# A one-layer hybrid decoder step: the front cut into small pieces, sample turns in another order, and the first norm's weight multiplied onto the raw projection weights by GpSimd

## What was changed

The broadcast of `norm1` over the rows' columns goes: a row tile is now multiplied by its rstd alone (`tensor_scalar`), and GpSimd multiplies each raw weight tile in place by `norm1` per input channel (`weigh_z`, 17 units, 0 and 1 in two halves between the rstds of the front, the rest at fixed places of its order); ScalarE's rounding waits for that. The first loads are in another order. The products of unit 0 are cut into pieces that stand between the transposes of row tiles 5 to 8, and the bias tables' products stand between the transposes of tiles 0 to 3. In the sample attention two key turns of job 1 stand ahead of the "vc" turns, the output turn of the first group comes one job later, and that of the second after the first prompt scores.

```diff
 EARLY_CP = 2
+ZG = [2, 4] + [m + 3 for m in range(2, NU)]
 
...
     keys = [("pe", 0), ("pe", 1)] + [("cp", b, kv) for b in range(NB) for kv in range(2)]
+    keys += [("kp", 1, b) for b in range(2)]
     keys += [("vc", x) for x in range(3)]
...
         if j + 2 < NSJ and SJOBS[j + 2][1] > 0:
-            keys += [("kp", j + 2, b) for b in range(4)]
+            keys += [("kp", j + 2, b) for b in range(2 if j + 2 == 1 else 0, 4)]
         if j >= 0:
             keys += [("P", j, k) for k in range(len(s_groups(j)))]
-            if j == 3:
+            if j == 4:
                 keys.append(("o", 0))
...
         newcols = at("newcols", [P, 4, TS], 226048)
+        gain1 = at("gain1", [P, KD], 54528)
         ystd = ysq[:, 0, :]
...
             load_x(xa[0], 0).then_inc(s["x_in0"], 16)
+            sp.dma_start(cpk[:, 0:P], A["c_pack"][:, 0:P]).then_inc(s["const_in"], 16)
+            for i in range(1, 4):
+                load_x(xa[i], i).then_inc(s[f"x_in{i}"], 16)
             sp.dma_start(distt, A["c_dist"]).then_inc(s["table_in"], 16)
             sp.dma_start(rbias[0:32, :], A["rel_bias"]).then_inc(s["table_in"], 16)
-            sp.dma_start(cpk[:, 0:P], A["c_pack"][:, 0:P]).then_inc(s["const_in"], 16)
-            sp.dma_start(gB[:, :], A["norm1"].to_broadcast([P, D])).then_inc(s["gain_in"], 16)
-            for i in range(1, 4):
-                load_x(xa[i], i).then_inc(s[f"x_in{i}"], 16)
+            with nc.allow_non_contiguous_dma(reason="per-channel gain"):
+                sp.dma_start(gain1[:, :], A["norm1"][0].rearrange("(k p) -> p k", p=P)).then_inc(s["gain_in"], 16)
             load_z(0)
...
 
-            def tables():
-
-                pe.wait_ge(s["table_in"], 16 * 2)
-                pe.wait_ge(s["prep"], 1)
-                pe.matmul(bank[0][0:NH, 0:BAND], rbias, distt[:, ND:ND + BAND], start=True, stop=True).then_inc(s["table_mm"], 1)
-                for c in range(CMPN):
+            def tables(part):
+
+                if part == 0:
+                    pe.wait_ge(s["table_in"], 16 * 2)
+                    pe.wait_ge(s["prep"], 1)
+                    pe.matmul(bank[3][0:NH, 0:BAND], rbias, distt[:, ND:ND + BAND], start=True, stop=True
+                              ).then_inc(s["table_mm"], 1)
+                    return
+                for c in range(5 * part - 5, 5 * part):
                     at = -(CBLK - 1) - STRIDE * (c - 8) - DLO
-                    mm = pe.matmul(bank[1][:, NH * c:NH * c + NH], distt[:, at:at + P], rbias, start=True, stop=True)
-                mm.then_inc(s["table_mm"], 1)
+                    mm = pe.matmul(bank[2][:, NH * c:NH * c + NH], distt[:, at:at + P], rbias,
+                                   start=True, stop=True)
+                if part == 3:
+                    mm.then_inc(s["table_mm"], 1)
 
...
 
-            def z_chunk(m, n):
+            def z_part(m, n, ks):
+
                 c0, w = chunks[n]
-                if n == 0 and m == U_V + 1:
-                    pe.wait_ge(s["std_done"], 1)
-                for k in range(KD):
+                for k in ks:
                     for wt, mv in ((zH, xH), (zH, xL), (zL, xH)):
...
                                        start=(k == 0 and wt is zH and mv is xH), stop=(k == KD - 1 and wt is zL))
-                mm.then_inc(s["z_mm"], 1)
-
+                if ks[-1] == KD - 1:
+                    mm.then_inc(s["z_mm"], 1)
+
+            def z_chunk(m, n):
+                if n == 0 and m == U_V + 1:
+                    pe.wait_ge(s["std_done"], 1)
+                if n == 0 and m == 1:
+                    pe.wait_ge(s["table_ev"], 1)
+                z_part(m, n, range(KD))
+
+            FIRST = {5: ((0, 0, 4),), 6: ((0, 4, 8),), 7: ((1, 0, 3),), 8: ((1, 3, 8), (2, 0, 8))}
 
             def z_between(i):
-                for n, after in ((0, 4), (1, 7), (2, 8)):
-                    if i == after:
-                        if n == 0:
-                            pe.wait_ge(s["fvec_ev"], 1)
-                            pe.wait_ge(s["zL_done"], 1)
-                        elif n == 1:
-                            pe.wait_ge(s["table_ev"], 1)
+                if i < 4:
+                    tables(i)
+                for n, k0, k1 in FIRST.get(i, ()):
+                    if n == k0 == 0:
+                        pe.wait_ge(s["zL_done"], 1)
+                    if k0 == 0:
                         pe.wait_ge(s["evac_xa"], 3 * n + 3)
                         pe.wait_ge(s["evac_xd"], 3 * n + 3)
-                        z_chunk(0, n)
-
-            tables()
+                    if n == 2:
+                        pe.wait_ge(s["table_ev"], 2)
+                    z_part(0, n, range(k0, k1))
+
             pe.wait_ge(s["const_in"], 16)
...
             mm.then_inc(s["gate_mm"], 1)
+            def turn_keys(j, b):
+
+                turn(("kp", j, b), [(P * x, P, page_slot(2 * SJOBS[j][0] + SJOBS[j][1] - 1, b)[:, x, 0:P]) for x in range(NPG)])
+
+            pe.wait_ge(s["page_in0"], 256)
+            for b in range(2):
+                turn_keys(1, b)
             pe.wait_ge(s["cmp_ev"], 2)
...
                     for b in range(5):
-                        if b < 4:
-                            turn(("kp", j, b), [(P * x, P, page_slot(pj, b)[:, x, 0:P]) for x in range(NPG)])
+                        if (2 if j == 1 else 0) <= b < 4:
+                            turn_keys(j, b)
                         if b >= 1:
...
                     pend.append((j, k))
-                if j == 3:
+                if j == 4:
                     turn_out(0)
             values(*pend.pop())
-            turn_out(1)
 
...
             pe.wait_ge(s["tri_in"], 16)
-            for _, _, jobs, tiles in steps():
+            for q, r, jobs, tiles in steps():
                 for job in jobs:
                     p_score(*job)
+                if q == r == 0:
+                    turn_out(1)
                 for n, x in tiles:
...
 
-                sc_.wait_ge(s[f"z_in{m % 3}"], 32 * (m // 3 + 1))
+                sc_.wait_ge(s["zg_done"], ZG[m])
                 if m >= 2:
...
                 evac_x(i)
-                if i in (2, 6):
-                    round_z(0 if i == 2 else 1)
+                if i in (3, 6):
+                    round_z(0 if i == 3 else 1)
             for m in range(NU):
...
             sc_.wait_ge(s["late_zero"], 4)
+            def drain_key(j, b_):
+                kb = KUNIT[("kp", j, b_)]
+                if kb >= 2:
+                    sc_.wait_ge(s["keys_used"], kb - 1)
+                drain(("kp", j, b_), [(kpT[kb % 2], lambda b: b)])
+
+            for b_ in range(2):
+                drain_key(1, b_)
             drain(("vc", 0), [(vcBD[HD * g:HD * g + NCMP, HD * g:HD * g + HD], lambda b, g=g: b[0:NCMP, HD * g:HD * g + HD])
...
                 drain(("vc", 1 + G), [(vctok[:, 1 + G, :], lambda b: b[:, 0:P])])
-
-            def drain_keys(j):
-                for b_ in range(4):
-                    kb = KUNIT[("kp", j, b_)]
-                    if kb >= 2:
-                        sc_.wait_ge(s["keys_used"], kb - 1)
-                    drain(("kp", j, b_), [(kpT[kb % 2], lambda b: b)])
 
...
                 if j + 2 < NSJ and SJOBS[j + 2][1] > 0:
-                    drain_keys(j + 2)
+                    for b_ in range(2 if j + 2 == 1 else 0, 4):
+                        drain_key(j + 2, b_)
                 if j < 0:
...
                         expo(j + 1)
-                if j == 3:
+                if j == 4:
                     drain_out(0)
...
                 dve.wait_ge(s["table_mm"], 1)
-                dve.tensor_scalar(fvec, bank[0][0:NH, 0:BAND], -1.0, None, ALU.mult).then_inc(s["fvec_ev"], 1)
+                dve.tensor_scalar(fvec, bank[3][0:NH, 0:BAND], -1.0, None, ALU.mult).then_inc(s["table_ev"], 1)
                 dve.wait_ge(s["table_mm"], 2)
-                dve.tensor_copy(ctab[:, :, :], bank[1][:, 0:CMPN * NH].rearrange("p (c h) -> p h c", h=NH)
+                dve.tensor_copy(ctab[:, :, :], bank[2][:, 0:CMPN * NH].rearrange("p (c h) -> p h c", h=NH)
                                 ).then_inc(s["table_ev"], 1)
...
                         dve.wait_ge(s[rs_], base + i + 1)
-                        if i == 0:
-                            dve.wait_ge(s[gain], 16)
                         free(i)
-                        dve.scalar_tensor_tensor(out=outs[i % len(outs)][0:n, :], in0=xs(i)[0:n, :], scalar=rstd[0:n, i:i + 1],
-                                                 in1=gB[0:n, :], op0=ALU.mult, op1=ALU.mult).then_inc(s[xn_], 1)
+                        dve.tensor_scalar(outs[i % len(outs)][0:n, :], xs(i)[0:n, :], rstd[0:n, i:i + 1], None, ALU.mult
+                                          ).then_inc(s[xn_], 1)
                     between(i)
...
                  "gain_in", 0, lambda i: dve.wait_ge(s["turn_x"], i - 1) if i >= 2 else None,
-                 lambda i: tables() if i == 2 else rest_z(0) if i == 4 else rest_z(1) if i == 8 else None)
```

(29 more changed lines are left out.)

## The program it belongs to

```python
def rmsnorm(x, g):
    y = x * lax.rsqrt(jnp.mean(x * x, axis=-1, keepdims=True) + EPS)
    return y * g

def project(h, w_in):                       # h = rmsnorm(x, norm1)
    z = h @ w_in                            # 1024 -> 2072 columns
    glu = z[..., :CONV_W] * sigmoid(z[..., CONV_W:OFF_POOL])
    u = z[..., OFF_POOL:OFF_Q]              # pooling group
    q, kv, gates = ...                      # attention inputs

conv_o = silu(layernorm(depthwise_conv31(glu) + b))
pool_o = (trailing means of u over 2/4/8/16 positions - u) @ w_pool * scale
nsa_o  = gates[0] * o_cmp + gates[1] * o_slc + gates[2] * o_win
x = x + concat(conv_o, pool_o, nsa_o) @ w_out
x = x + (silu(gate) * up) @ w_down          # of rmsnorm(x, norm2) @ w_gu
y = rmsnorm(x, final_norm)
```

## Where the time went without the edit

| | |
|---|---|
| time, median of 3 runs | 1495.32 us (1494.06 to 1495.93) |
| profiled execution: its own time, its span | 1494.79 us, 1493.0 us |
| TensorE (PE) busy | 1434.3 us, 96% |
| VectorE (DVE) busy | 765.7 us, 51% |
| ScalarE (ACT) busy | 488.9 us, 33% |
| GpSimd (POOL) busy | 461.2 us, 31% |
| chain that ended last | PE 89%, DVE 5%, ACT 3%, issue 2%, DMA 1% |
| granted TensorE clock, mean | 0.992 of full |

### One profiled run, no edit

One profiled execution on the slowest core, in us unless ns is written; L12 is line 12 of the kernel. 1 busy time (PEld: TensorE's weight loads), 2 busy tenths in 40 slices (PEclk: granted clock), 3 DMA queues, 4 the chain that ended last, 5 costly groups with the idle time before them and its releaser, 6 DMA issues.

```text
span 1493.0 us, 23048 instructions
## 1 busy us (share of the span) xinstructions
PE 1434.3 (96%) x9191; PEld 1363.1 (91%) x9191; DVE 765.7 (51%) x1283; ACT 488.9 (33%) x984; POOL 461.2 (31%) x455
## 2 busy tenths in 40 slices
PE   6999999988999999999999999999999999999996
PEld 6999988657987787899999999999999999999996
DVE  5489934226878777522424343524253344435257
ACT  5122124236777678422312111211121122112123
POOL 1103301566988889344120101010100101010105
PEclk9999999999999999999999999999999999999999
DMA  8731114943111110233110211202020202111112
GB/s 204 184 77 43 46 32 130 304 106 85 44 29 29 29 30 15 58 87 86 57 32 25 64 41 45 65 25 75 11 75 18 71 22 64 38 52 57 29 50 117
DMA packets 165819, 99.05 MB, mean 66 GB/s; under 512 B 35650, under 2 KB 160537, under 8 KB 165633
## 3 DMA queue, kind: packets, MB, share of 16 engines
q1 hardware_dynamic: 163217, 88.71, 21.4%
q0 software_dynamic: 2496, 8.88, 2.3%
HBM read 78.33 MB, written 13.19 MB: 61 GB/s over the span
## 4 chain that ended last, share of the span: by engine, by line
PE 89%; DVE 5%; ACT 3%; issue 2%; DMA 1%; POOL 0%; POOLq 0%; DVEq 0%; SPq 0%; ACTq 0%
PE psA L1113 16%; PE psB L1113 16%; PE psC L1113 16%; PE psC L763 5%; PE psA L814 4%; PE psB L814 4%; PE psC L814 4%; PE psA L1143 2%; PE psB L1143 2%; PE psC L1143 2%; PE psD L1083 1%; PE psD L1084 1%; PE psD L763 1%; DVE ybuf L1736 1%; PE psB L1060 1%
## 5 line engine op out<-in xcount | busy, mean ns | idle before, releaser
L2287 POOL TENSOR_TENSOR hid<-hid,rstdB 128x352 f32<-128x352 f32 x66 | 74.8, 1165 | 627.7 <-ACT hid L1573 627.7
L1506 ACT CAST wH<-wraw 128x1024 fp32r<-128x1024 f32 (+1 forms) x132 | 86.8, 658 | 257.7 <-PE psC L1113 176.7
L1957 DVE TENSOR_TENSOR wL<-wraw,wH 128x1024 fp32r<-128x1024 f32 (+1 forms) x132 | 107.6, 815 | 36.6 <-ACT wH L1506 36.6
L2260 POOL TENSOR_SCALAR wide<-wide,small 128x128 f32<-128x128 f32 (+7 forms) x64 | 109.4, 1727 | 23.3 <-DVE small L1931 23.1
L1113 PE MATMUL psB<-gH,wH 128*128 128x352 f32 x352 | 113.7, 323 | 0.0
L1113 PE MATMUL psA<-gH,wH 128*128 128x352 f32 x352 | 113.6, 323 | 0.0
L1113 PE MATMUL psC<-gH,wH 128*128 128x352 f32 x352 | 113.5, 323 | 0.0
L1113 PE MATMUL psA<-gL,wH 128*128 128x352 f32 x352 | 112.9, 321 | 0.0
L1113 PE MATMUL psC<-gL,wH 128*128 128x352 f32 x352 | 112.9, 321 | 0.0
L1113 PE MATMUL psA<-gH,wL 128*128 128x352 f32 x352 | 112.8, 321 | 0.0
L1113 PE MATMUL psC<-gH,wL 128*128 128x352 f32 x352 | 112.8, 320 | 0.0
(11 more groups left out here) (424 smaller groups left out, 4218.9 us busy)
## 6 DMA issues: line engine op xcount, KB each, us to landing
wraw<-in_w_gu SPq DMA_DIRECT2D x44, 512.0 KB
wraw<-in_w_down SPq DMA_DIRECT2D x80, 128.0 KB
zraw<-in_w_in SPq DMA_DIRECT2D x12, 512.0 KB
xa<-in_x_prompt SPq DMA_DIRECT2D x8, 512.0 KB, 8.7
pages<-in_cache_cmp_kv SPq DMA_DIRECT2D x32, 128.0 KB, 2.4
qS<-qH SPq DMA_DIRECT2D x32, 128.0 KB, 2.4
qS<-qL SPq DMA_DIRECT2D x32, 128.0 KB, 2.4
xs<-in_x_prompt SPq DMA_DIRECT2D x8, 512.0 KB, 3.8
```

Source lines behind the costliest of these rows:

```text
L1506: sc_.copy(wH[:, par, 0:nk, :], wraw[:, par, 0:nk, :]).then_inc(s["wH_done"], 1)
L1957: dve.tensor_tensor(wL[:, par, 0:nk, :], wraw[:, par, 0:nk, :], wH[:, par, 0:nk, :].bitcast(F32), ALU.subtract).then_inc(s["wL_done"], 1)
L2260: pool.tensor_scalar(p, p, precs[q % 4][:, r:r + 1], None, ALU.mult).then_inc(s["scaled"], 1)
L2287: pool.tensor_tensor(hid[:, n, :], hid[:, n, :], rstdB[:, c0:c0 + cw], ALU.mult).then_inc(s["up_scaled"], 1)
```

## Timing with the edit

Slower: a run takes 0.9% more time than it did.

The changed kernel takes 1510.08 us (median of 4, 1507.4 to 1511.41), the kernel before, on the same chip, 1495.39 us: the ratio is 1.009, with a 95% interval of 1.0078 to 1.0101. It is slower by about 14 us. The profiled execution has a span of 1507.5 us against 1493.0 us.

What follows compares the result with a forecast made beforehand. TensorE was taken as bound by slower feeders: the norm pipeline in front, later VectorE. 1495.3 - 10.5 (front) + 12 (projection) - 3.5 (sample turns) = 1493.3, less 2 for overlap: 1491.5 us, range 1482 to 1499.

Steps and rivals of the forecast that it cites:

- The front: Before unit 1: without the gain load ScalarE paces at 2.4 us a tile, TensorE reaches unit 1 near 38; 10.5 us gained.
- The projection stage: Units' weight multiplies on GpSimd slow VectorE's taps: units 10 to 15 cost about 8 us, unit 7 about 4; loss 12 us.
- The price of one multiply: Projection stage: a GpSimd multiply of about 2.7 us costs VectorE 1.5 us a unit, scaled from 8.2 lost per 14.3.
- The hold at unit 7: Projection stage: unit 7's multiply stands behind GpSimd's first pooling sums; VectorE waits some 7 us more, about 4 reach TensorE.
- The sample turns: Sample attention: TensorE's waits for group outputs are filled and two key turns put into an idle place; 3.5 us gained.
- The strongest other way: Projection: units 4 to 16 slow VectorE, unit 7's hold passes fully; 20 us against 14 gained, about 1501 us; slower 0.29.
- the 2 us taken off for GpSimd work in idle places: Last term of the sum: some GpSimd work falls where VectorE waits anyway, so 2 us come off 1493.3.

## Looking back

### Why the prediction was wrong

It was wrong in its direction: 1491.5 us was forecast, with 0.49 for faster, and the kernel takes 1510.08 us.

**Main cause.** The kernel is slower because GpSimd's multiplies of the raw projection weights stop VectorE, which runs the convolution taps and the low halves of the weights in one order and had no slack left in the second half of the projection. With each multiply replaced by an empty instruction at the same place, everything else unchanged, the kernel took 1493.03 us instead of 1510.08, and the projection stage 156.32 us instead of 173.39. With the multiply alone added to the kernel before, it took 1514.83 us. The cause is the collision and not the extra work: ScalarE doing the same multiply gave 1491.57 us. Nor is it only that the weights come late: with unit 7's multiply moved ahead of GpSimd's pooling sums VectorE no longer waited there, and the kernel still took 1507.86 us.

**The front, forecast to give 10.5 us: it gave 1.3.** This is the largest error. The forecast let ScalarE set the pace at 2.4 us a tile and had TensorE slip its work into gaps. There are hardly any: after its first transposes TensorE waits 2.23 us for the tables' load, which now stands behind the row tiles, and 1.48 us for a row tile. TensorE takes 1.97 us for a tile's transposes there (1.04 us later, at 37 us) and 2.30 us for each third of the table products that the change put between them, so each of the next three tiles takes 4.1 us, and from 28.8 us on it works 17.9 us without a wait. Taking the table products out of the front moved unit 1 by 5.1 us and showed this, though the products cost more than that behind it (1492.74 us in all). Nor was the broadcast gain load the limit that it seemed: the kernel before with the multiply moved, and its table products in one block as before, reached unit 1 no earlier (48.19 against 47.96 us). The 1.3 us themselves are no larger than the difference of 2.2 us between two profiles of the old front. A 3.6 us wait of VectorE at the very start is no gain when TensorE is the one that ends last.

**The projection stage, forecast to lose 12 us: it lost 17.65.** The mechanism was right, the sizes were not. The price of one multiply, 1.5 us, was scaled from what VectorE lost per us of GpSimd beside it, with 2.7 us for a multiply. GpSimd's time there already held its own waiting, so that ratio says little, and the 2.7 us do not follow from the pooling add named for them (3.86 us for 1176 elements would give 3.4). One multiply takes 1.91 us when undisturbed and mostly 2.6 to 3.2 us beside taps, and VectorE loses 1.5 to 2.3 us to it: six taps with one beside them took 10.61 us instead of 8.96, and the stretch from the low half of unit 9 to that of unit 11, with four of them, 38.9 us instead of 31.6. The forecast also left out what a late VectorE does to TensorE: behind a gap of 13.0 us the granted clock was 0.79 of full, and two units took 25.5 us instead of 23.3; behind a second gap of 1.8 us a group of 48 matmuls took 9.56 us instead of 7.78. So 13.8 us of the stage's loss are more waiting, and some 4 us slower matmuls.

**The hold at unit 7** (VectorE waiting there because unit 7's multiply stands behind the pooling sums)**, forecast to wait some 7 us of which 4 reach TensorE.** The wait was 7.37 us. By itself it cost 0.6 us (156.32 against 155.74 us in the stage when the multiplies were empty and the wait still 6.28 us), since VectorE had a lead of 8.1 us over TensorE there. Moving unit 7 ahead of the sums removed the wait and gained only 2.4 us of the stage: the pooling sums and two multiplies then ran beside the taps, six of which took 16.07 us. Hold and collision are two ways of paying for the same GpSimd work, and adding them up, as the forecast did, is only right by chance. What the hold did, together with the multiplies' own length, was to use up the whole lead, which the kernel before spent on its pooling sums, 8.2 us of slowed taps ahead of unit 10.

**The sample turns, forecast to give 3.5 us: right, at the low edge of what was measured.** The sample attention is 5.78 us shorter, some 3 us are given back in the prompt attention, and alone in the kernel before the new order took 1492.88 us, a ratio of 0.9963 (0.9949 to 0.9977), which is 3.4 to 7.6 us.

**The strongest other way** was put at 1501 us with 0.29 for slower. It was the right mechanism: all units' multiplies slow VectorE while it paces TensorE. It was still counted against 14 us of gains, of which the front's 10.5 did not exist. That one term, taken from the waits of two engines that do not end last, turned the sign: with 1.3 in its place the same sum gives 1500.7 us. The rest of the way to 1510 is the projection stage's 5.7 us above its forecast, the 2 us taken off for GpSimd work in idle places, and 1.7 us of the sample turns' 3.5 that the changed kernel's profile does not show behind the projection (5.78 gained, 3.95 given back).

### What to carry to other kernels

Before moving elementwise work to GpSimd, look at what VectorE runs at that time: if its instructions have two SBUF inputs and it has no slack, each GpSimd multiply with two inputs of 128x1024 took 1.5 to 2.3 us away from it here, about its own undisturbed 1.91 us, whichever engine seems idle in the averages. ScalarE with a scale for each partition did the same work at 2.45 us a unit and cost nothing. And a wait at the start of a stage is worth something only if the engine that ends the stage last would start earlier by it: add up that engine's own work first, at the clock it has there.

### What the runs showed of the hardware that was not expected

Reading is what collides, and the price followed what GpSimd reads. A VectorE tap of 1.56 us was lengthened by nothing beside a GpSimd fill of 128x1024 (six taps took 17.15 and 8.95 us as without it), by 0.78 us beside a multiply with two inputs of 128x512, by 0.86 us (0.8 to 1.1 over the run) beside a multiply with one input of 128x1024, and by 1.64 us beside one with two inputs of 128x1024. The Trainium skill, page "SBUF — State Buffer", section "SBUF: two separate sides", says that VectorE with two SBUF inputs and a GpSimd instruction that reads SBUF contend for a shared port pair: whichever starts first has it for its whole instruction, and the other blocks fully. For the two-input multiply these traces agree in size: with one beside it, one tap took 3.84 us instead of 1.56, 2.3 us more, and the multiply took its undisturbed 1.91 us, although the tap is recorded as starting 0.55 us before it, so that the order is not as the rule has it. For the one-input multiply they do not: it is 2.84 us long and cost a tap 0.86 us, so VectorE did not stand still for the whole of it. Nor is it always VectorE that pays: GpSimd's first pooling sum in the changed kernel, 2.17 us long when undisturbed, took 4.63 us beside taps that kept their 1.56 us. The chain of waits of the changed kernel shows the tap of 3.84 us:

```profile
172.97 1.33 issue
174.30 3.84 DVE ybuf L1761
178.14 1.14 DVE zL L1730
```

In the whole stage the price was proportional too: multiplies over half the elements cost 8.2 of the 17 us.

A pause of TensorE costs more than its length: 13.8 us of added waiting made the stage 17.65 us longer. In the changed kernel the granted clock is 0.75 and 0.79 of full at 150 to 180 us, in the kernel before 1.00 there; some of the matmuls of 352 columns behind the pause follow each other at 0.29 us, the 1.2 GHz level (352 columns in 0.29 us), instead of 0.16 us.

Small matmuls gain little where TensorE runs faster: the eight transposes of a row tile took 1.97 us early in the changed kernel's front and 1.04 us at 37 us, but the table products (30 with 8 columns, two with 384) took 8.0 us in the front of the kernel before and 5.9 us after unit 1.

The same front does not take the same time twice: in the kernel before and in that with only the sample turns changed, whose front is the same program, the state transposes started at 47.96 and 45.75 us, with the granted clock at 0.83 in 30 to 40 us in the one and 0.67 in 20 to 30 us in the other. Gains of 2 us in such a front can't be read from one profile.
